# A two-layer hybrid block: early norm and projections of x, the scan spread over attention units, experts in another order

**Trace summary.** The page is one execution under the profiler, slowest core; times in us unless marked ns, Lnnn a source line. Parts: engine busy times, 40 slices in busy tenths (PEclk is TensorE's granted clock), DMA queues, the critical chain, the costliest instruction groups (busy, mean ns, idle before and its releaser), DMA issues.

```text
span 2045.1 us, 20265 instructions
## 1 busy us (share of the span) xinstructions
PE 1834.6 (90%) x8590; PEld 888.2 (43%) x8590; DVE 541.4 (26%) x1311; ACT 281.4 (14%) x655; POOL 25.6 (1%) x31
## 2 busy tenths in 40 slices
PE   5999699699999999998896878899987998969897
PEld 2454344444444554445455555343332443323433
DVE  3115556442232343001316454101100010010012
ACT  2121133212000000000221321001100011000100
POOL 0000100000000000000000000000000000000000
PEclk8999789698999999999898587999997999979999
DMA  9123331135645695533111015999999999999881
GB/s 349 62 72 114 123 118 48 36 102 207 225 165 190 198 331 186 172 106 101 54 49 55 1 41 209 391 358 373 392 390 393 375 366 390 389 393 388 295 310 43
DMA packets 227097, 437.61 MB, mean 214 GB/s; under 512 B 9640, under 2 KB 79656, under 8 KB 226856
## 3 DMA queue, kind: packets, MB, share of 16 engines
q1 hardware_dynamic: 226984, 435.99, 59.1%
HBM read 434.92 MB, written 1.05 MB: 213 GB/s over the span
## 4 chain that ended last, share of the span: by engine, by line
PE 82%; DVE 6%; SPq 4%; issue 3%; DMA 3%; ACT 1%; POOL 1%; POOLq 0%; DVEq 0%
PE bank L1027 15%; PE bank L928 14%; PE bank L497 10%; PE bank L1040 7%; PE bank L984 6%; PE bank L935 4%; SPq L1227 3%; PE bank L596 3%; PE bank L714 2%; PE bank L608 2%; PE bank L991 2%; PE bank L735 2%; DVE mem L1571 2%; DVE Y L1571 2%; DMA mem<-in_moe_w_down 2%
## 5 line engine op out<-in xcount | busy, mean ns | idle before, releaser
L928 PE MATMUL bank<-mem,X 128*64 128x512 f32 (+1 forms) x1536 | 331.2, 579 | 47.8 <-issue 44.0
L1027 PE MATMUL bank<-mem 128*128 128x512 f32 (+1 forms) x768 | 313.7, 562 | 1.5 <-ACT mem L1305 1.5
L1305 ACT ACTIVATE mem<-bank 128x256 f32<-128x256 f32 (+4 forms) x260 | 115.7, 454 | 781.5 <-PE bank L1027 320.0
L497 PE MATMUL bank<-mem 128*128 128x512 f32 (+1 forms) x512 | 208.8, 566 | 4.8 <-ACT mem L1305 4.8
L928 PEld LDWEIGHTS bank<-mem,X 128*64 128x64 f32 x1536 | 108.6, 141 | 235.5 <-issue 221.5
L1027 PEld LDWEIGHTS bank<-mem 128*128 128x128 f32 x768 | 144.4, 192 | 148.0 <-issue 143.0
L1571 DVE TENSOR_TENSOR GATE<-GATE,bank 128x256 f32<-128x256 f32 (+1 forms) x72 | 23.8, 359 | 552.2 <-ACT GATE L1305 552.2
L1040 PE MATMUL bank<-mem 128*128 128x512 f32 x352 | 158.9, 592 | 0.0
L984 PE MATMUL bank<-mem,GATE 128*64 128x512 f32 x640 | 144.6, 594 | 2.9 <-DMA mem<-in_moe_w_down 2.9
L497 PEld LDWEIGHTS bank<-mem 128*128 128x128 f32 x512 | 99.1, 196 | 105.7 <-issue 96.9
L1305 ACT ACTIVATE GATE<-bank 128x256 f32<-128x256 f32 (+2 forms) x120 | 41.2, 371 | 587.0 <-PE bank L928 422.6
(11 more groups left out here) (206 smaller groups left out, 1423.8 us busy)
## 6 DMA issues: line engine op xcount, KB each, us to landing
mem<-in_moe_w_gate SPq DMA_DIRECT2D x80, 1024.0 KB, 13.7
mem<-in_moe_w_up SPq DMA_DIRECT2D x80, 1024.0 KB, 14.2
mem<-in_moe_w_down SPq DMA_DIRECT2D x40, 2048.0 KB, 16.1
mem<-in_w_ada SPq DMA_DIRECT2D x24, 1024.0 KB, 5.1
mem<-in_w_ada SPq DMA_DIRECT2D x10, 2048.0 KB, 8.5
mem<-in_ffn_w_gate SPq DMA_DIRECT2D x20, 1024.0 KB, 5.3
mem<-in_ffn_w_up SPq DMA_DIRECT2D x20, 1024.0 KB, 7.9
mem<-in_ffn_w_down SPq DMA_DIRECT2D x20, 1024.0 KB, 9.8
```

The costliest lines, as they stand in the source:

```text
L497: last = mm(o, lhsT(k), rhs(k), start=(k == 0), stop=(k == KD - 1))
L928: last = mm(o[64 * h:64 * h + 64, 0:n], xe[:, k, 0:64], gu[:, k, :, n // 2 * h:n // 2 * h + n // 2], start=k == 0, stop=k == KD - 1)
L1027: last = mm(bank[4 + b][:, 0:2 * u], ht[:, k, (b0 + b) * P:(b0 + b) * P + P], gu[:, k, :, 0:u], k == 0, k == KD - 1)
L1305: return nc.scalar.activation(o, i, func, **kw)
```

**Starting point.**

| what | value |
|---|---|
| median of 3 runs | 2047.35 us (2044.41 to 2049.94) |
| the profiled execution's own time, and its span | 2046.99 us, 2045.1 us |
| PE, DVE, ACT busy | 1834.6, 541.4, 281.4 us |
| mean granted TensorE clock | 0.927 |
| moved by DMA | 437.61 MB, mean 214 GB/s |
| DVE busy between 1150 and 1200 us (attention of layer two) | 26.34 us |
| granted clock there | 0.79 |
| first product of the first expert | 1283.11 us |
| TensorE on the expert from 1283.11 us (96 rows) | to 1380.8 us, about 97 us |
| TensorE on the next one, from 1384.19 us (64 rows) | to about 1451 us, 66 us |
| experts that the chain shows in turn | 96, 64, 64, 96, 64, 64, 96, 96 rows |
| DMA rate while its engines are full (1540 to 1560 us) | 391 GB/s |

**Reference program.**

```python
for i in range(2):
    # modulation of c and c_ctx by w_ada[i]; norm and modulation give hx, hc
    p_x, p_c = hx @ w_in[i], hc @ w_in[i]        # q, k, v, z, xbc, dt, hy
    att = window_attention(q, k, v, k_ctx, v_ctx)       # 8 heads of 64
    ssd = bidirectional chunked scan(xbc, dt)           # chunks of 128
    hy  = gated long convolutions(hy)                   # by DFT products
    x  += gate * (concat(norm(att), norm(ssd * silu(z)), group_norm(hy)) @ w_out[i])
    # the same for ctx in layer 0 only
    # then the channel mixer: layer 0 dense swiglu (x and ctx), layer 1 on x alone:
    #   8 experts, two of them per row: out += combine[:, e] * swiglu(t, wg[e], wu[e], wd[e])
```

**Modification.** Layer two's norm of x's rows runs in the ctx pass of the feed-forward (step 16), its transposes into a free bank behind steps 17 to 20. A tile of w_in is loaded early into a fourth slot. Layer two projects q of x and k, v, z of x first, then transposes ctx. The scan's states, products, outputs and norm are cut into parts that follow attention units 0 to 9. In layer one, the turning of q and k is interleaved with the scan's blocks. The norms of attention and of the long convolutions are split by block. The table now holds an order of the experts too: expert 0, then alternately one of the other form and one of the same form.

```diff
@@ VectorE, in the feed-forward
+                if b == 1 and G == EARLY_NORM_STEP:
+                    normalize(1, range(2))
+                if b == 1 and early_quarter(G) is not None:
+                    early_features(*early_quarter(G))
@@ TensorE, in the feed-forward
+                    if early_quarter(G) is not None:
+                        early_turn(*early_quarter(G))
+            def early_turn(b, half):
+                if half == 0:
+                    c.hear(xn_ready)
+                for k in range(4):
+                    kk = 4 * half + k
+                    last = nc.tensor.transpose(bank[6][:, k * P:k * P + P], xn[:, b, kk * P:kk * P + P], ident)
+                last.then_inc(mod_full, 1)
@@ TensorE, layer two
+            def second_projections():
+                pe.wait_ge(mod_free, len(NEXT_TILES) + 4)
+                w = tile(512)
+                for b in range(2):
+                    o = S.open()
+                    S.close(over_k(o[:, :], lambda k: ht[:, k, b * P:b * P + P], lambda k: w[:, k, :]))
+                    marks["q", 1, b] = S.n
+                tile_ends(S)
+                w = tile(512)
+                pe.wait_ge(dtw_in, 32)
+                pe.wait_ge(sum_free, 4)
+                kvz_block(1, w, 0)
+                kvz_block(1, w, 1)
+                to_features(xn, [2, 3], xn_ready)
...
+                kvz_block(1, w, 2)
+                kvz_block(1, w, 3)
+                tile_ends(S)
+                xbc_products(1)
...
+        SCAN_STATES, SCAN_SEG, SCAN_GRAM, SCAN_OUT, SCAN_NORM = [0, 1, 2, 3], [4, 6], [5, 7], [6, 8], 9
+            def scan(i):
+                if i in SCAN_STATES:
+                    states(1, i)
+                for b in range(2):
+                    if i == SCAN_GRAM[b]:
+                        ssd_grams(1, b)
+                    if i == SCAN_OUT[b]:
+                        ssd_outputs(1, b)
+                for b in range(2):
+                    if i == SCAN_SEG[b]:
+                        ssd_scores(1, b)
@@ the end of an attention unit, on each engine
                     hyena(layer, i)
+                    if layer == 1:
+                        scan(i)
@@ VectorE, layer one's scan
+                for b in range(NB):
+                    turn_keys(layer, b)
+                    ssd_mix(layer, b)
+                    if b < NB - 1:
+                        ssd_decays(layer, b + 1)
...
@@ the table of the experts
-                    tab = table[:, 0:2 * NE].rearrange("p (e w) -> p e w", w=2)
-                    link(v.tensor_copy(tab[:, :, 0], few))
-                    c.tell(v.tensor_copy(tab[:, :, 1], wide), table_ready)
-                    c.done()
+                    number = con("iota")[:, 0:NE]
+                    link(tt(kind[:, 1, :], few, few[:, 0:1].broadcast_to([P, NE]), ALU.is_equal))
+                    link(v.tensor_scalar(kind[:, 0, :], kind[:, 1, :], -1.0, 1.0, ALU.mult, ALU.add))
+                    link(v.memset(rank[:, :, 0:2], 0.0))
+                    for e in range(2, NE):
+                        link(tt(rank[:, :, e:e + 1], rank[:, :, e - 1:e], kind[:, :, e - 1:e], ALU.add))
+                    link(v.tensor_scalar(rank, rank, 2.0, None, ALU.mult))
+                    link(v.tensor_scalar(rank[:, 1, :], rank[:, 1, :], 1.0, None, ALU.add))
...
+                    for w, what in enumerate((few, wide, number)):
+                        link(tt(taken, pairs, bc_in(what, NE), ALU.mult))
+                        link(v.tensor_reduce(place, taken, AX_X, ALU.add))
+                        link(v.tensor_copy(table[:, NE * w:NE * w + NE], place))
+                    dve.sem_inc(table_ready, 1)
@@ SyncE, the loads of the experts
-                        wg, wu, wd = [rows_of(w, e) for w in ("moe_w_gate", "moe_w_up", "moe_w_down")]
+                        if e == 1:
+                            sp.wait_ge(table_ready, 1)
+                        at = expert_at(sp, e) if e else 0
+                        wg, wu, wd = [rows_of(w, at) for w in ("moe_w_gate", "moe_w_up", "moe_w_down")]
```

More of the change, by code:

```diff
@@ L232, in hybrid_block @@
         mat = [mat_even] * (MSTEPS - 1) + [mat_last]
+        kind, rank = [GATE[:, 2560 + 16 * i:2576 + 16 * i].rearrange("p (w e) -> p w e", w=2) for i in range(2)]
+        pairs, taken = [GATE[:, 2592 + 64 * i:2656 + 64 * i].rearrange("p (e f) -> p e f", e=NE) for i in range(2)]
+        place = GATE[:, 2720:2728]
         mgu = [mem[:, i * MSLOT:i * MSLOT + 8192].rearrange("p (k w f) -> p k w f", k=KD, w=2) for i in range(MSLOTS)]
@@ L282, in fcon @@
             return fpos if name == "pos" else fdecay[:, FILT[name][0]:FILT[name][1]]
-        table = ctx.enter_context(nc.sbuf_tensor("table", [P, 2 * NE + 2 * TURNS + 1], mybir.dt.int32))
+        table = ctx.enter_context(nc.sbuf_tensor("table", [P, 3 * NE + 2 * TURNS + 1], mybir.dt.int32))
         def con(name):
@@ L353, in tiles @@
                     yield ada_src(0, t), i % 2
+            if layer == 1:
+                for i, slot in zip((2, 1, 0, 3, 4), (3, 0, 1, 0, 1)):
+                    lo, hi = IN_TILES[i]
+                    yield (A["w_in"][layer, :, lo:hi], hi - lo), slot
+                for t in range(2):
+                    yield (A["w_out"][layer, :, 512 * t:512 * t + 512], 512), t
+                return
             late = [(ada_src(0, t), slot) for t, slot in zip(LATE_TILES, (2, 1, 2, 1))]
@@ L588, in xbc_products, with kvz_block @@
                 tile_ends(S)
+            def kvz_block(layer, w, b):
+                o, d = S.open(), V.open()
+                for k in range(KD):
+                    last = mm(o[:, :], ht[:, k, b * P:b * P + P], w[:, k, :], start=k == 0, stop=k == KD - 1)
+                    dt_last = mm(d[:, 0:8], ht[:, k, b * P:b * P + P], dtw[:, k, :], start=k == 0,
+                                 stop=k == KD - 1)
+                S.close(last)
+                V.close(dt_last)
+                marks["kvz", layer, b] = S.n
             def kvz_products(layer):
@@ L593, in kvz_products @@
                 for b in range(NB):
[L594 to L601, removed]
+                    kvz_block(layer, w, b)
                     if b == 1:
@@ L641, in projections @@
                 w = tile(384)
[L642 to L687, removed]
@@ L689, in attention @@
-            def attention(layer):
+                hy_product(layer, w, 0)
+                ssd_scores(layer, 0)
+                hy_product(layer, w, 1)
+                ssd_grams(layer, 0)
+                ssd_scores(layer, 1)
+                hy_product(layer, w, 2)
+                tile_ends(S)
+                ada_products(0, LATE_TILES[0])
+                ssd_outputs(layer, 0)
+                ssd_grams(layer, 1)
+                ssd_scores(layer, 2)
+                w = tile(384)
+                hy_product(layer, w, 3)
@@ new lines, in first_projections @@
+                g_last = len(tile_done)
+                tile_done.append(None)
+                ada_products(0, LATE_TILES[1])
+                ada_sums()
+                ssd_outputs(layer, 1)
+                ssd_grams(layer, 2)
+                ssd_scores(layer, 3)
+                hy_product(layer, w, 4)
+                ada_products(0, LATE_TILES[2])
+                ada_sums()
+                ssd_outputs(layer, 2)
+                ssd_grams(layer, 3)
+                hy_product(layer, w, 5)
@@ new lines, in first_projections @@
+                tile_done[g_last] = (S.full, S.n)
+                ada_products(0, LATE_TILES[3])
+                ssd_outputs(layer, 3)
+                ada_sums()
+                ada_sums()
+            def second_projections():
[12 more added lines that the diff above has]
+                to_features(xn, [2, 3], xn_ready)
+                S.drained()
+                V.drained()
+                kvz_block(1, w, 2)
+                kvz_block(1, w, 3)
+                tile_ends(S)
+                xbc_products(1)
+                sum_steps(1)
+                w = tile(384)
+                hy_product(1, w, 0)
+                hy_product(1, w, 1)
+                turn_xbc(1)
+                hy_product(1, w, 2)
+                tile_ends(S)
+                turn_qk(1)
+                w = tile(384)
+                for ch in range(3, 6):
+                    hy_product(1, w, ch)
+                tile_ends(S)
@@ L698, in attention @@
                     V.close(nc.tensor.transpose(o[:, 0:P], tokp[:, b, 512:640], ident))
+            def attention(layer):
                 S.drained()
@@ L1103, in _ @@
                     pe.wait_ge(table_ready, 1)
-                    more = experts(pe, lambda e, rows: expert_job(e, e > 0, e < NE - 1, rows))
+                    more = experts(pe, lambda e, rows, *_: expert_job(e, e > 0, e < NE - 1, rows))
                     put_back(NE - 1)
@@ L1281, in _ @@
                 if layer > 0:
+                    rsqrt(srst[:, 0:2], ssum[:, 0:2], mhalf[:, 0:2])
+                    for b in range(2, NB):
```

(169 more changed lines are left out.)

327 lines of the change are left out of this document (175 added, 152 removed).

**Effect.** New time over old: 0.9556, so faster.

The changed kernel takes 1956.07 us in the median of four runs (1951.11 to 1960.2), against 2046.35 us for the kernel before (2044.41 to 2049.94): a ratio of 0.9556, 95% interval 0.9528 to 0.9584, so 90.3 us or 4.4% faster. The profiled execution took 1951.11 us with a span of 1949.3 us, at a mean granted clock of 0.949 (0.927 before).

The account below looks back on a forecast made before the run. Layer two's mixer was taken as bound by chains of waits, the experts by TensorE and DMA in turn. Gains of 12 + 38 + 8 + 48 + 8 = 114 us gave 1935 us, range 1900 to 1985.

Parts of the forecast that it names:

- The experts: Layer two's experts: alternating 96-row and 64-row ones removes idle DMA and tail, less 5 to 7 us for the table; gain 48 us.
- transfers bind nearly throughout: In the alternating experts, a pair needs 178 us of transfers against 163 of TensorE, with three slots bridging the difference.
- The 163: TensorE time in us claimed for a pair of experts, one of 96 rows (97 us) and one of 64 (66 us).
- The scan: Layer two's scan, spread over 16 attention units: the stretch of 122 us shrinks to some 84; gain 38 us.
- the floor: VectorE's own work in layer two's stretch of scan and attention units, about 65 us, as the least it could take.
- The boundary: From feed-forward to layer two: some 5 of 20 us left, an estimated 3 us more in the feed-forward; gain 12 us.
- The norms at the end of attention: Norms at the end of attention, taken out of its tail: gain 8 us.
- Layer one: Layer one's keys interleaved with its scan and its norms spread over units: gain perhaps 8 us.
- The sum of 114 us: All gains together, 12 + 38 + 8 + 48 + 8 us, giving a forecast time of 1935 us.

**Why the prediction was right in its direction and mis-sized in its terms.**

The changed kernel is 90.3 us faster, and three parts of it carry nearly all of that, each measured by putting it back alone: alternating wide (96 rows) and narrow (64 rows) experts is worth 42.6 us (1998.7 without it), spreading the scan over the attention units 24.3 us (1980.41 without it), x's norm and transposes inside the feed-forward 15.6 us (1971.65 without them). They add to 82.5 us. The main cause is the new order of the experts.

**The experts.** The forecast was that two narrow experts in a row leave TensorE waiting for weights, that two wide ones at the end let DMA run dry, and that alternating saves 48 us net of the longer table. For the old order the mechanism is right: with it put back, TensorE waits 16.6 and 13.9 us for down weights, and the experts take 766.5 us instead of 724.7. The size was too large: the trace gives 37.3 us in the experts less 4.9 ahead of them (the table takes 5 to 7, it was said), which is 32.3. Idle time was not all of it: the same 4768 matmuls kept TensorE busy for 675.3 us instead of 686.6, at a granted clock of 0.97 instead of 0.95, which the forecast did not name. The step that failed is "transfers bind nearly throughout". I compared a pair's 163 us of matmuls with 178 us of transfers and left out what TensorE loses between experts. The 163 was also too small: the first wide expert before ended at 1383.65 us and not at 1380.8, so it took 100.5 us and not 97, and a pair without any waits measured 168.4. A pair takes 182 us in the changed kernel (1403.60 to 1586.02), of which 12 are waits. Cutting the down loads of seven experts in half left the time where it was, 1952.85 us. The lost time is the jump over code that isn't run: 11 us each time a wide expert follows a narrow one, two blocks of instructions further on. With only the form that is used at each place in the program, these waits vanished, two waits of 14 us for weights came in their place, and the kernel took 1934.08 us; with the down loads halved as well, 1906.9. Transfers were close behind all the same: without the jumps they set the pace, at 177.7 us a pair.

So alternating took away the waits for weights but jumps over nearly as much code as the old order: the chain shows three waits of 11 us, 33.7 in all, where the kernel before had two of 10.6 and 10.7 and three of 4.4 to 5.9, 37.0 in all. The page "Runtime: NRT & Kernel Launch" of the Trainium skill, section "Instruction fetch mechanics", says that prefetch is sequential and that a taken branch to a target outside the fetched pages stalls the engine until the page has come. The runs here agree, and put 4.4 to 6.4 us on a jump over one block, 9.7 to 11.5 us on two. The profile's queue for instructions moved two or three packets in the long waits and one in the short ones, and 70 instead of 84 in the whole run when the unused forms were left out. In all the long waits the DMA engines were full of weights as well (shares of 1.03 to 1.05), so what such a jump costs beside an idle queue isn't shown.

**The scan.** The forecast was a stretch of 122 us from the scan's first step to the last attention unit that shrinks to some 84, a gain of 38 us. It is 81 us now (1062.71 to 1143.47), so that stretch was right, and VectorE is busy 64 of the 81 us against the 65 that I had called the floor. But the projections grew: they took 97.6 us from first product to the scan and take 108.2 to the first unit now. In the kernel before, three of the six input products of the long convolutions lay inside those 122 us, 13.7 us of TensorE, and they now stand ahead of the first unit. Two of them are this piece of the chain before:

```profile
1090.04 9.87 PE bank L497 x32
```

The turns of q and k (1.9 us of TensorE), ctx's transposes and the wait behind them (about 4) went there too, while the states' products (4.1) left. The miss is that the net 10.6 us was nowhere in the sum. Together the gain is 30.6 us. With the scan's steps run in a row, 24.3 us came back. Part of it is the clock: in that run the first units' score products take 2.00 us until about 1134 us and 1.05 later, in the changed kernel 1.05 from 1074 on. Six units take about 5.0 us each there (1103.66 to 1133.67), and the same products at the higher clock some 2.7, so by an estimate from these rows the clock is up to 14 of the 24 us. No run separated the two effects. The section "Part 1: The HAM clock gate" of "TensorE: Matmul & The Clock Gate" in the Trainium skill has the clock follow how busy the array has lately been. The trace agrees in part: 0.68 was granted in the scan in a row, with TensorE busy 27.65 of 40 us, and 0.94 with the scan spread, with 72.92 of 81. But behind the scan in a row the clock stayed at 0.55 although TensorE counts as busy for 38.35 of 40 us.

**The boundary.** The forecast left 5 us of a gap of 20 and added 3 us of transposes to the feed-forward, for 12 us. The gap went to nothing, and output and feed-forward grew by 0.3 us. Putting x's norm behind the feed-forward cost 15.6 us; its trace has a gap of 13.9 us and a first product that is 2.8 slower, less 2.1 by which the feed-forward ends earlier. The term was too small by 4 us if that run is the measure, by 8 if the two traces are.

**The norms at the end of attention.** The forecast gave 8 us for taking them out of attention's tail; 1.3 came in layer two (10.99 to 9.73 us between the last unit and the output turns). The norms of the last block can't start before its last unit, and they, with two rounds to GpSimd of 1.46 and 1.02 us, are most of that tail. Only what belongs to the first block moved. This term was mis-sized the most, in proportion.

**Layer one.** The forecast gave 8 us for turning the keys between the scan's blocks and for norms spread over the units, and the traces show 12.1 (9.4 ahead of its first unit, 2.7 from there to its output turns). No run tried this part alone, so what in it gave the time isn't shown; the chain before had one GpSimd step of 6.78 us for all the keys there, while no GpSimd step in the new chain ahead of the first unit is longer than 1.02 us.

The sum of 114 us was thus 24 too high against the medians: 16 of it from the experts, 7 from the norms, 7 from the scan, less some 12 from the boundary and layer one; the other 6 are the profiled run's lead over the median.

**What to carry to other kernels.**

When work with a compute-bound and a transfer-bound form streams its weights through a few slots, alternate the forms, and check both limits with everything in between counted: a pair's time is matmuls plus what the engine loses at each handover. If a wait before a block of code is put down to nothing in the profile, look at what the program jumps over there, before blaming late data; halving the bytes tells the two apart cheaply, and leaving the unused code out shows what the jump costs. Work cut from a serial chain and hung behind the steps of a busier stage gains twice, since the array's clock stays up, but the pieces that move elsewhere have to be put into the sum.

**What was unexpected of the hardware.**

A conditional block that is skipped costs time on TensorE: 4.4 to 6.4 us where one form of an expert was jumped over (the form that is run has 596 matmuls on average, 4768 over eight experts, with as many weight loads), 9.7 to 11.5 us where two were. The wait ahead of the first expert, in which TensorE also reads the table, fell by 6.3 us, from 9.42 to 3.13, when the one block in its way was left out. With the down loads halved the long jumps cost 9.7 to 9.9 us instead of 11.1 to 11.5; why isn't shown. TensorE can also count as busy while its clock is low: 38.35 of 40 us at 0.55 granted, behind the scan in a row. A limit can also hide completely behind another: halving the down loads of seven experts was worth 3 us with the jumps in place, within the spread of the runs, and 27 us without them.
